# One LayerNorm step of VectorE, or two copies of ScalarE, behind each pair of output products

### What does this kernel compute?

```python
def layer_norm(x, g, b):
    xf = x.astype(jnp.float32)
    mu = jnp.mean(xf, axis=-1, keepdims=True)
    var = jnp.mean(jnp.square(xf - mu), axis=-1, keepdims=True)
    y = (xf - mu) * lax.rsqrt(var + LN_EPS) * g.astype(jnp.float32) + b.astype(jnp.float32)
    return y.astype(x.dtype)

def block_out(x, o_attn, c, w_out, ln1_g, ln1_b, w_up, w_down, ln2_g, ln2_b):
    n, t = x.shape[0], x.shape[1]
    mixed = jnp.concatenate([o_attn.astype(x.dtype).reshape(n, t, D_ATTN), c], axis=-1)
    z = jnp.einsum('nte,ed->ntd', mixed, w_out)
    h = layer_norm(DN_ALPHA * x + z, ln1_g, ln1_b)
    f = jnp.einsum('ntf,fd->ntd', jnp.square(jax.nn.relu(jnp.einsum('ntd,df->ntf', h, w_up))), w_down)
    return layer_norm(DN_ALPHA * h + f, ln2_g, ln2_b)
```

### What does the change do?

Behind a pair, the list is now worked off by one entry, and by two only if the next entry is a copy. The four sub and mul steps of each half then stand behind four pairs and not two; the list of tile 0 ends behind place 16 and not 12. What is left of tile 1's list behind places 18 and 19 (two subs, two muls) becomes two subs, and the muls follow the first hidden product.

```diff
@@ back_order @@
         if st == 0:
             steps.append(("stat", 0))
             todo += norm_order(0)
         elif st == 17:
             drain(99)
             steps.append(("stat", 1))
             todo += norm_order(1)
         else:
-            drain(2)
+            drain(2 if todo and todo[0][0] == "hT" else 1)
```

### Where does the old version spend its time?

The page is one execution under the profiler, slowest core; times in us unless marked ns, Lnnn a source line. Parts: engine busy times, 40 slices in busy tenths (PEclk is TensorE's granted clock), DMA queues, the critical chain, the costliest instruction groups (busy, mean ns, idle before and its releaser), DMA issues.

```text
span 1592.9 us, 32304 instructions; the slowest of 8 cores (1583.5 to 1592.9 us)
## 1 busy us (share of the span) xinstructions
PE 1510.2 (95%) x12216; PEld 1130.3 (71%) x12216; DVE 945.5 (59%) x1334; ACT 520.6 (33%) x1064; POOL 330.8 (21%) x310
## 2 busy tenths in 40 slices
PE   3799999999979999999999999999999999999986
PEld 1466556888647678778778687686786877865775
DVE  0499999899826534973545444454454444442774
ACT  0001222342667622464114033051240420402566
POOL 2010000000012023422033051240420512301342
PEclk9999999999979999999999999999999999999998
DMA  9786785346489972635445645646557444593122
GB/s 132 120 132 107 151 160 119 91 105 120 82 133 159 166 154 56 130 83 110 85 75 99 120 81 93 120 91 114 93 92 130 82 81 78 106 176 66 52 84 81
DMA packets 80759, 171.75 MB, mean 108 GB/s; under 512 B 25520, under 2 KB 59728, under 8 KB 71392
## 3 DMA queue, kind: packets, MB, share of 16 engines
q0 software_dynamic: 38288, 114.53, 43.8%
q1 hardware_dynamic: 42320, 55.15, 14.2%
HBM read 260.80 MB, written 40.19 MB: 189 GB/s over the span
## 4 chain that ended last, share of the span: by engine, by line
PE 82%; DMA 7%; DVE 4%; ACT 3%; issue 3%; POOL 1%; DVEq 0%; ACTq 0%; POOLq 0%; SPq 0%
PE psum L1412 25%; PE psum L694 24%; PE psum L1332 12%; PE psum L1331 12%; PE psum L1339 5%; DMA slots<-winP 3%; DMA vc<-cvP 3%; DVE acc L1625 2%; DMA v<-vscr 1%; ACT cB L889 1%; DVE acc L1598 1%; DVE acc L1718 1%; ACT acc L1569 1%; PE psum L786 1%; DMA xr<-xTP 1%
## 5 line engine op out<-in xcount | busy, mean ns | idle before, releaser
L1412 PE MATMUL psum<-hid,raw 128*128 128x344 bf16 x2688 | 393.3, 309 | 1.6 <-ACT hid L1540 1.6
L1412 PEld LDWEIGHTS psum<-hid,raw 128*128 128x128 bf16 x2688 | 262.9, 98 | 130.3 <-issue 1.9
L1024 DVE SCALAR_TENSOR_TENSOR cacc<-u_ext,pch_s,cacc 128x1062 f32<-128x1062 bf16 x210 | 264.6, 1317 | 1.0
L694 PE MATMUL psum<-xo_s,slots 128*128 128x344 bf16 (+2 forms) x1440 | 217.5, 314 | 5.7 <-DMA slots<-winP 5.7
L1711 DVE TENSOR_TENSOR acc<-psum,acc 128x344 f32<-128x344 f32 x240 | 124.0, 517 | 153.1 <-PE psum L1412 153.1
L694 PEld LDWEIGHTS psum<-xo_s,slots 128*128 128x128 bf16 x1440 | 141.7, 99 | 81.3 <-issue 6.5
L1529 ACT COPY tmp<-psum 128x516 f32<-128x516 f32 x72 | 42.0, 584 | 370.1 <-PE psum L1332 370.1
L1241 POOL TENSOR_TENSOR ln_Q<-ln_Q,tmp 128x172 f32<-128x172 f32 (+5 forms) x105 | 93.6, 895 | 169.1 <-ACT tmp L1563 89.1
L1279 POOL TENSOR_TENSOR raw<-raw 128x2048 bf16<-128x2048 bf16 x24 | 97.7, 4072 | 135.5 <-DVE X L1655 135.5
L542 POOL DMA_DIRECT2D slots<-winP x38 | 20.2, 545 | 387.0 <-PE psum L694 353.3
L1535 ACT ACTIVATE tmp<-tmp 128x516 f32<-128x516 f32 x96 | 60.5, 630 | 93.6 <-DVE tmp L1681 60.9
(11 more groups left out here) (201 smaller groups left out, 2696.9 us busy)
## 6 DMA issues: line engine op xcount, KB each, us to landing
raw<-wupP POOLq DMA_DIRECT2D x32, 1024.0 KB, 8.6
raw<-wdnP POOLq DMA_DIRECT2D x28, 1024.0 KB, 8.6
slots<-winP POOLq DMA_DIRECT2D x38, 512.0 KB, 10.8
wo<-woutP POOLq DMA_DIRECT2D x16, 512.0 KB, 19.8
ks<-ck SPq DMA_DIRECT2D x8, 1020.0 KB, 10.6
vs<-cv SPq DMA_DIRECT2D x8, 1020.0 KB, 15.7
xo_s<-xo POOLq DMA_DIRECT2D x8, 532.0 KB, 25.0
koutT<-kst SPq DMA_DIRECT2D x24, 172.0 KB, 4.5
```

The lines of the kernel that those rows point to most:

```text
L694: mm = pe.h.matmul(out, l, r, start=(i == 0), stop=(i == n - 1))
L1024: dve.h.scalar_tensor_tensor(out=o, in0=i_, scalar=pch[:, ch, j:j + 1], in1=o, op0=ALU.mult, op1=ALU.add).then_inc(*M.up("tap", ch, j))
L1412: mm = pe.h.matmul(ps(b, n), w[:, (1, 0, 3, 2)[2 * h2 + f2], j % 2, p, :], hid[(4 * blk + p) % 5][:, f2, t0:t0 + n], start=(k == 0), stop= ...
```

### How fast was the old version?

| what | value |
|---|---|
| time, median of 3 | 1593.02 us |
| profiled execution: time, span of the slowest core | 1593.93 us, 1592.9 us |
| spans of the 8 cores | 1583.5 to 1592.9 us |
| PE, DVE, ACT, POOL busy over the span | 95%, 59%, 33%, 21% |
| pairs and tile 1's first places (PE) | 629.4 to 689.6 us |
| VectorE, four operations of one pair, worked off without a wait | 2.37 us (666.93 to 669.30) |
| VectorE busy in 630 to 700 us | 61.0 of 70 us |
| PE waiting for the last copy of tile 2 (ACT L1511), 628 to 730 us | 2.0 us, once |

### What was predicted before the run?

TensorE was taken to bound most of the kernel, but not the output pairs, where VectorE works nearly without a break. ScalarE's last chain starts 2.5 us earlier, 0.5 to 1 us given back: 1593.0 - 2.0 = 1591.0 us, range 1588.5 to 1594.2.

### What happened to the run time?

Run time stayed within half a per cent, up by 0.35%.

The changed kernel is slower: 1599.14 us against 1593.14 us for the kernel before, medians of 7 runs each; the ratio is 1.0035, with a 95% interval of 1.002 to 1.005. The profiled execution took 1596.83 us, with core spans of 1583.5 to 1595.8 us.

The account below looks back on a forecast made before the run.

Parts of the forecast that it names:

- VectorE bounds the stage and not TensorE: Pairs of output products: from 632 to 698 us VectorE works nearly without a break, its work unchanged; TensorE bounds most elsewhere.
- TensorE's wait of 2.85 us for a PSUM bank: At the bursts of places 7 and 8: the 2.85 us should vanish, without being the gain.
- the last places: Places 18 and 19: tile 2's last product is read before tile 1's second sub, 1.7 us earlier.
- the wait for rows: VectorE's one long wait, 2.50 us for a residual row: most should go, with residuals added earlier in the second block.
- The other side: Residual loads meet weight loads elsewhere, two 2.5 us waits replace one on VectorE's chain: 1596 us; chance of over 0.2% slower 0.09.
- the late copies of tile 0 hold the first hidden product: After the output products: part of the slower case of 1596 us; chance of over 0.2% slower 0.09.
- ScalarE's last chain: From 696.79 us until the last copy, for which TensorE waits: it was counted to start 2.5 us earlier.
- later muls: Muls of tile 1, in ScalarE's last chain: coming later, they give back 0.5 to 1 us.

### Why was the prediction wrong?

**The main cause.** The prediction said 1591.0 us, and the kernel took 1599.14 us. The stage below goes from the first statistics product of tile 0 to VectorE's first sum behind the last copy of tile 2, 97.3 us on the mean core before and 100.1 us after the change; a row is the residual that a DMA brings for one product. The changed order takes VectorE's work away from the time in which the rows are slow. In the kernel before, the four steps of the second half (4.87 us for each two) stood behind places 7 and 8, over the time in which two loads of 1024 KB of weights fill the DMA engines (share 0.99 to 1.05). After the change four pairs of copies for ScalarE stand there; VectorE needs 2.37 us for a pair and TensorE 3.52 us, so it catches up and then waits for residual rows: 7.9 us on the mean core and 10.9 us on core 1, against 4.2 and 2.5 us. The rows themselves are nearly as slow before the change: on core 1 one took 13.5 us, but VectorE, busy with steps, came to it 1.5 us after it had landed. VectorE sets the length of the stage, so most of the added idle time is added to it. With all rows from the first product of tile 2 on left out, the changed kernel's stage fell from 100.1 to 93.7 us, and that of the kernel before only from 97.3 to 94.9 us: the rows cost 6.4 us and 2.4 us, and the 4.0 us between them, less a gain of 1.2 us, are the 2.8 us that the stage grew. In time, too, the change was no longer slower with these rows left out (ratio 0.9991).

**Right: VectorE bounds the stage and not TensorE.** The prediction said that TensorE's wait of 2.85 us for a PSUM bank would vanish and that this would be worth nothing, as VectorE works nearly without a break and its work is unchanged. It did not vanish: behind the waits for rows, TensorE has five such waits on core 1, 6.7 us in all. But the second half holds. With no rows to wait for, TensorE's bank wait of 2.8 us among the pairs went with the change, and the stage became only 1.2 us shorter, about the 1.3 us that the last places alone bring.

**Wrong: that the wait for rows would shrink.** The step that failed reads: VectorE's one long wait, 2.50 us for a row, comes from loads issued late, behind the bursts of steps, and with residuals added earlier most of it should go. I took the issue to be what delays a row. It is the traffic: on core 1 five rows took 13.8 to 16.7 us beside the two weight loads, and rows took 1.9 to 3.5 us with these moved away. The trace of the kernel before had it already. The row of the 2.50 us was given out at 670.81 us, 6.1 us before VectorE was ready for it, and took 8.5 us; it landed at 679.33 us, 0.2 us behind a third weight load that was given out 1.1 us before it. The DMA view of the kernel before, core 1, 670.2 to 671.5 us:

```profile
raw<-wupP POOLq DMA_DIRECT2D x1, 1024.0 KB, 9.4
xr<-xTP SPq DMA_DIRECT2D x1, 172.0 KB, 8.5
```

A burst of steps was not the cause of the wait but its cover. I had the product times and the loads in view, and did not ask where VectorE would stand while the weights came in.

**The other side was named, but too small and with too low a chance.** The sentence on it had the row loads meet the weight loads at other places, which is what happened, and put two waits of 2.5 us in place of one, at 1596 us, inside a chance of 0.09. The waits on core 1 are 8.35 and 2.58 us. The other part of it, that the late copies of tile 0 hold the first hidden product, did not come: on core 1 TensorE went from the last product of tile 2 into the first hidden product, at 692.78 us, without a wait.

**Half right: the last places.** The prediction counted 2.5 us less at the start of ScalarE's last chain, 1.7 us of it for the last product of tile 2, which is read ahead of the second sub, and 0.5 to 1 us given back by later muls. With this part alone the product was read 1.9 us earlier and 0.6 us were given back, a stage shorter by 1.3 us. It brought no time: what follows the stage took 1.3 us more, as on 7 of 8 cores and not on one the granted clock behind the stage was 0.66 for 5 us, and the kernel took 1595.93 us, ratio 1.0021. The clock was a term that the sum did not have. In the whole change it is on 2 of 8 cores, and so not what made that slower.

**The size of the loss.** The stage of the mean core grew by 2.8 us, the time by 6.0 us. Part of this is the metric: in the timed runs the mean core lost 3.4 us and the slowest 5.0 us. In the profiled execution the four cores that began the stage after 621.5 us waited 8.8 to 11.0 us for rows and the others 4.5 to 7.4 us; with only tile 0's steps spaced, the five that began after 621 us waited 9.7 to 11.6 us and the others 5.6 to 8.3 us. A core that comes late and waits longer ends last. In the kernel before it was not so: the core that began last, at 627.66 us, waited least, 2.5 us. Why late cores wait longer after the change was not tried.

### What carries over to other kernels?

Before work of an engine is spread more evenly, look at which waits it covered: work that an engine does while a slow load is on its way costs nothing there, and most of its time when it comes behind the load. Where an engine that is not TensorE bounds a stage, count its idle time by what ends it, place by place, also where it has none yet: an engine that is made to catch up meets the next limit. Here single steps in the very places where the weights come in cost nothing (ratio 1.0001), and steps spaced so that four pairs without any stand there cost 0.57%. A median over a stretch can hide the transfer that matters: that of five 86 KB rows was 4.8 us, and two of the five took 15.2 and 16.7 us.

### What did the runs show of the hardware?

Small loads from one queue wait for large ones in another. In 600 to 730 us, on all cores of the six traces that have the rows, no residual row of 86 or 172 KB took over 4.0 us when no weight load of 1024 KB was in flight; beside the weight loads rows took up to 16.7 us in the changed kernel and up to 16.4 us in the kernel before. What counts is when the large load lands. In the kernel before, core 1, the five rows given out from 670.81 to 675.76 us landed from 679.33 to 680.72 us, right behind the weight load of 669.73 to 679.12 us. In the same traces 326 rows were given out more than 0.2 us behind a weight load that had over 4 us still to go, and not one landed before it. The Trainium skill, page "DMA: Bandwidth & Descriptors", section "Queues, rings and completion order", says that each DMA engine takes turns between the queues that have work, a packet at a time. By that rule a row need not wait for the whole of a weight load. These rows did, and their measured landing decides.

A short fall of the granted clock cost time where TensorE set the pace, and none where it waited for others. At 0.66 over the 5 us behind the stage's end, what follows the stage took 870.7 to 871.8 us, and 869.0 to 869.8 us at 1.00, on 64 cores of eight traces. In the changed kernel without the rows, four cores had such a fall inside the stage, and their stages are as long as those of the other four (93.6 to 93.7 us): what they lost is missing from TensorE's wait at the end of the stage, which the other four have, 1.96 us long. With single steps behind places 18 and 19 alone, TensorE of core 0 had waited 1.84 and 1.96 us before the fall behind the stage; in the kernel before it had waited 1.86 and 1.96 us and the clock stayed at 1.00. What makes the difference is open.
